# A two-layer streaming encoder: attention heads issued in pairs, normalised before the transpose; mLSTM projections in quarter tiles

**Profile.** The page is one execution under the profiler, slowest core; times in us unless marked ns, Lnnn a source line. Parts: engine busy times, 40 slices in busy tenths (PEclk is TensorE's granted clock), DMA queues, the critical chain, the costliest instruction groups (busy, mean ns, idle before and its releaser), DMA issues.

```text
span 2772.9 us, 40837 instructions
## 1 busy us (share of the span) xinstructions
PE 2708.8 (98%) x17152; PEld 2657.8 (96%) x17152; DVE 1450.7 (52%) x2331; ACT 606.7 (22%) x1276; POOL 926.5 (33%) x430
## 2 busy tenths in 40 slices
PE   8899999999999999999999999999999999999997
PEld 7798899999999999999999988899999999999997
DVE  7966465444444444566955037645444444444566
ACT  4534332000000000044122136522000000000043
POOL 3312033333333333432534220034333333333430
PEclk9999899999999999999999999999999999999999
DMA  4101021111111111112222232311111111111111
GB/s 142 41 24 63 5 82 54 46 46 46 46 46 46 46 46 46 47 46 95 77 89 84 85 122 76 132 38 54 46 46 46 46 46 46 46 46 46 47 46 63
DMA packets 62655, 162.48 MB, mean 59 GB/s; under 512 B 7552, under 2 KB 33152, under 8 KB 61192
## 3 DMA queue, kind: packets, MB, share of 16 engines
q1 hardware_dynamic: 34224, 114.12, 13.2%
q10 hardware_dynamic: 28248, 45.75, 4.7%
HBM read 139.43 MB, written 20.42 MB: 58 GB/s over the span
## 4 chain that ended last, share of the span: by engine, by line
PE 91%; DVE 4%; ACT 3%; issue 1%; ACTq 0%; DMA 0%; DVEq 0%
PE ps L437 29%; PE ps L439 29%; PE ps L438 29%; PE ps L628 1%; PE ps L865 1%; PE ps L658 1%; DVE cs L1523 1%; PE ps L640 0%; DVE uc L1239 0%; PE ps L580 0%; ACT L2042 0%; ACT dw L2022 0%; DVE ss L1301 0%; ACT kw L2027 0%; DVE hb L1567 0%
## 5 line engine op out<-in xcount | busy, mean ns | idle before, releaser
L437 PE MATMUL ps<-xh,wh 128*128 128x352 f32 x3432 | 1119.0, 326 | 21.1 <-DVE xl L963 12.8
L438 PE MATMUL ps<-xl,wh 128*128 128x352 f32 x3432 | 1112.5, 324 | 0.0
L439 PE MATMUL ps<-xh,wl 128*128 128x352 f32 x3432 | 1112.3, 324 | 0.0
L502 POOL TENSOR_TENSOR wh<-raw,seeds 128x1024 fp32r<-128x1024 f32 x199 | 400.7, 2014 | 1654.9 <-PE ps L439 1619.2
L437 PEld LDWEIGHTS ps<-xh,wh 128*128 128x128 f32 x3432 | 649.9, 189 | 24.7 <-issue 16.6
L438 PEld LDWEIGHTS ps<-xl,wh 128*128 128x128 f32 x3432 | 649.8, 189 | 1.7
L439 PEld LDWEIGHTS ps<-xh,wl 128*128 128x128 f32 x3432 | 649.8, 189 | 0.0
L504 POOL TENSOR_TENSOR wl<-raw,wh 128x1024 fp32r<-128x1024 f32 x208 | 527.5, 2536 | 133.1 <-ACT wh L1644 109.4
L1078 DVE TENSOR_TENSOR tmpa<-ps,rstd 128x352 f32<-128x352 f32 x132 | 69.1, 524 | 719.9 <-PE ps L439 711.0
L437 PE MATMUL ps<-hh,wh 128*128 128x352 f32 x1056 | 340.4, 322 | 0.0
L439 PE MATMUL ps<-hh,wl 128*128 128x352 f32 x1056 | 340.0, 322 | 0.0
(11 more groups left out here) (266 smaller groups left out, 2450.2 us busy)
## 6 DMA issues: line engine op xcount, KB each, us to landing
raw<-wstream SPq DMA_DIRECT2D x208, 512.0 KB, 3.6
vod<-stage ACTq DMA_DIRECT2D x72, 128.0 KB, 1.9
vb<-vod ACTq DMA_DIRECT2D x9, 512.0 KB, 3.9
ob<-vod ACTq DMA_DIRECT2D x9, 512.0 KB, 3.8
x<-xT ACTq DMA_DIRECT2D x2, 2112.0 KB, 8.1
xsave<-x ACTq DMA_DIRECT2D x1, 4224.0 KB, 12.6
x<-xsave ACTq DMA_DIRECT2D x1, 4224.0 KB, 14.1
yT<-ybuf SPq DMA_DIRECT2D x6, 704.0 KB, 3.3
```

Of the source, the lines that this page charges most:

```text
L437: pe.matmul(out, whi, mhi, start=first, stop=False)
L438: pe.matmul(out, whi, mlo, start=False, stop=False)
L439: return pe.matmul(out, wlo, mhi, start=False, stop=last)
L502: pool.tensor_tensor(hi, raw[:, r, :], zero, ALU.add).then_inc(hi_made, 1)
```

**Timings so far.**

- median of three runs: 2775.41 us
- profiled execution, its own time: 2774.68 us
- its span: 2772.9 us
- PE busy: 2708.8 us (98%)
- VectorE / ScalarE / GpSimd busy: 1450.7 / 606.7 / 926.5 us
- stretch 195 to 350 us (attention): PE busy 144.93, VectorE 82.61, ScalarE 61.78 us; granted clock 0.89
- stretch 1688 to 1776 us (mLSTM): PE busy 82.90, VectorE 66.04, ScalarE 56.72 us; granted clock 1.00

**Reference program.**

```python
# attention
s = jnp.einsum('...qkgd,...skd->...kgqs', q, k) * (B_HEAD_DIM ** -0.5) + bias     # bias = -slope * distance
p = jax.nn.softmax(jnp.concatenate([s, sink], axis=-1), axis=-1)[..., :-1]
o = jnp.einsum('...kgqs,...skd->...qkgd', p, v)
# mLSTM, one chunk; q and k are block-diagonal projections (4x4 blocks) of uc
s = jnp.einsum('nthd,nshd->nhts', q, k) * dw
num = einsum(s, v) + w_prev * einsum('nthd,nhde->nthe', q, c_m)
h = num / max(|den|, exp(-m_t))
c_new = decay * c_m + einsum('nhs,nshd,nshe->nhde', ws, k, v)
```

**Modification.** Attention: the scores of both key heads alternate matmul by matmul, on rows 0 to 63 and 64 to 127 of the array. Queries are scaled by -0.125/slope when they leave PSUM, so that one VectorE operation adds the distances, scales and takes the maximum; the separate reduction is gone. The probabilities, not the outputs, are divided by their sum, ahead of the transposes. The outputs of both key heads are then made with the values as weights, feature-major, on the two column halves of the array, so that the transposes of outputs are gone. The fills are placed by query block, and the fourth moves ahead of the loop.

mLSTM: the projections are done in quarter tiles (64 rows by 64 columns), with a matching layout of the state and its four transfers in place of one. PSUM banks are dealt anew, so that the key projection waits for six state updates and not for the output's low part. The causal mask is added by GpSimd instead of VectorE, the eight updates come in a row, and loads of the output gate are issued earlier. The RG-LRU gates of tiles 2 and 3 and the transposes of the values move by two units.

```diff
+            def half_tile(a, half, f):
+                return a[64 * half:64 * half + 64, :, f, :]
+            def state_half(a, half, f):
+                at_p = 64 * (half ^ f)
+                return a[at_p:at_p + 64, :, half, :]
+        FILL_A = {0: 4, 1: 6, 4: 9, 5: 11, 6: 12, 7: 13}
+        FILL_B = {0: 5, 1: 7, 3: 8, 4: 10, 7: 14, 8: 15}
+        FILL_BANK = (7, 6, 5, 4) + 12 * (7,)
...
+            def mask(n):
+                pool.wait_ge(ab_in, 16 * (n + 1))
+                pool.tensor_tensor(dw, dw, cmask.to_broadcast([P, H, P]), ALU.add).then_inc(dwm_ready, 1)
...
             def scores(n):
                 for g in range(4):
+                    for kvh in range(2):
+                        half = slice(kvh * HD, (kvh + 1) * HD)
+                        mm = pe.matmul(ps[0:w, 2 * kvh + g // 2, (g % 2) * 256:(g % 2) * 256 + 256],
+                                       qt0[half, g, col:col + w], kt[half, kcol:kcol + 2 * P], start=True, stop=True)
...
             def outputs(n):
+                for kk in range(2):
+                    for kvh in range(2):
+                        half = slice(kvh * HD, (kvh + 1) * HD)
+                        mm = pe.matmul(ps[half, 6, :].rearrange("p (g t) -> p g t", g=4)[:, :, 0:w],
+                                       vtok[:, vslot + kk, half],
+                                       pts[:, kvh, :, :].rearrange("p (g k) t -> p g k t", k=2)[:, :, kk, 0:w],
+                                       start=(kk == 0), stop=(kk == 1))
-            def transpose_o(n):
...
             def attention():
+                for n in range(NQ):
+                    transpose_p(2 * n)
+                    if n + 1 < NQ:
+                        scores(n + 1)
+                    transpose_p(2 * n + 1)
+                    if n in FILL_A:
+                        fill(FILL_A[n])
+                    outputs(n)
+                    if n in FILL_B:
+                        fill(FILL_B[n])
...
-                if u in (12, 14, 17):
+                if u in (12, 14, 19):
...
             def front(n):
+                def project(w, b0):
+                    for h in range(H):
+                        for half in range(2):
+                            rows_h = slice(64 * half, 64 * half + 64)
+                            for f in range(2):
+                                at_p = 64 * (half ^ f)
+                                mm = pe.matmul(ps[at_p:at_p + 64, b0 + half, cols_h], cbd[rows_h, w, 2 * h + f, rows_h],
+                                               uu[rows_h, 2 * h + f, ds(ucol, P)], start=True, stop=True)
+                if n >= 1:
+                    pe.wait_ge(cup_read, 1 + 8 * n - 2)
+                project(1, 2)
+                pe.wait_ge(cup_read, 1 + 8 * n)
+                project(0, 0)
...
             def biased(h):
-                    ins = dve.scalar_tensor_tensor(ss[0:w, kvh, g, :], dist[0:w, var, :], -8.0 * SLOPE[4 * kvh + g],
-                                                   sps, ALU.mult, ALU.add)
+                    ins = dve.tensor_tensor_reduce(ss[0:w, kvh, g, :], dist[0:w, var, :], sps, -8.0 * SLOPE[4 * kvh + g],
+                                                   -3.0e38, ALU.add, ALU.max, sm[0:w, kvh, 0, g:g + 1])
-                step(dve.tensor_reduce(r[0], ss[0:w, kvh, :, :], AX.X, ALU.max))
...
             def shares(h):
-                dve.tensor_tensor(otok[0:w, :, kvh, :], ov, r[5].to_broadcast([w, 4, HD]), ALU.mult).then_inc(o_read, 1)
+                dve.tensor_tensor(ss[0:w, kvh, :, :], ss[0:w, kvh, :, :], r[5].to_broadcast([w, 4, 2 * P]),
+                                  ALU.mult).then_inc(p_ready, 1)
...
             def chunk(n, last, nxt):          # VectorE
                 for u in range(4):
                     update(n, u)
+                for u in range(4, 8):
+                    update(n, u)
+                if nxt is not None and last is not None:
+                    out_low(last)
...
+                if nxt is not None:
+                    weigh(nxt)
                 for h in range(H):
                     step.mark(dve.bn_stats(st[:, 6 * h:6 * h + 6], hb[:, h, :]))
-                    decays(nxt)
```

More of the change, by code:

```diff
@@ L140, in build @@
         ctail = at("ctail", o_vecs + NVEC + 336, [P, KT, 2, 3])
-        assert NVEC + 336 + 48 <= 536
+        qscale = at("qscale", o_vecs + NVEC + 384, [P, 4])
+        assert NVEC + 384 + 4 <= 536
         sqx = at("sqx", m + 4248, [P, 12, TW])
@@ L329, in build @@
         across_done = sem("across_done")
+        ob_read = sem("ob_read")
         arow_sent = sem("arow_sent")
@@ L488, in _ @@
                      B1_GATE + 1: XLN["mix1"] + KT * 2, B1_GATE + 2: XLN["mix1"] + KT * NT}
-            for b in range(NBLK):
+            def mask(n):
+                pool.wait_ge(ab_in, 16 * (n + 1))
+                pool.tensor_tensor(dw[:, :, :], dw[:, :, :],
+                                   cmask[:, :].rearrange("p (o t) -> p o t", o=1).to_broadcast([P, H, P]),
+                                   ALU.add).then_inc(dwm_ready, 1)
+            for b in range(NBLK):
+                if b == B1_OUT + 2:
+                    mask(0)
+                if b == B1_OUT + NW:
+                    for n in range(1, CH):
+                        mask(n)
                 j, r = b % NW, b % NRAW
@@ L616, in fill, with scores @@
                     unit(B0_OUT + j, tt, bank(7)).then_inc(fill_done, 1)
-            def scores(h):
-                n, kvh = h // 2, h % 2
+            def scores(n):
                 col, w = q_cols(n)
@@ L642, in transpose_p, with outputs @@
                 mm.then_inc(pt_done, 1)
-            def outputs(h):
-                n, kvh = h // 2, h % 2
+            def outputs(n):
                 w = q_cols(n)[1]
                 vslot = n if n < NQ - 1 else NQ
[L648 to L651, removed]
+                pe.wait_ge(pt_out, 2 * n + 2)
+                if n >= 1:
                     pe.wait_ge(oh_ready, n)
@@ L676, in attention @@
                 scores(0)
-                scores(1)
                 fill(1)
                 fill(2)
[L680 to L691, removed]
+                fill(3)
+                for n in range(NQ):
[8 more added lines that the diff above has]
+                        fill(FILL_B[n])
             def ffn(layer, b0):
@@ L797, in _ @@
                     pe.wait_ge(m0_in, 16 * 5)
[L798 to L800 removed]
+                if u in (12, 14, 19):
+                    lru_gates((12, 14, 19).index(u))
+                if u == 22:
                     transpose_v()
[L802 removed]
+                if u == 25:
                     pe.wait_ge(v_ready, 3)
@@ L857, in front @@
                 ucol = TP + 3 if n == 0 else TAKEN[n] * P
[L859 to L866, removed]
+                if n >= 1:
+                    pe.wait_ge(cup_read, 1 + 8 * n - 2)
+                def project(w, b0):
+                    for h in range(H):
+                        cols_h = slice(h * P, (h + 1) * P)
+                        for half in range(2):
[4 more added lines that the diff above has]
+                                               uu[rows_h, 2 * h + f, ds(ucol, P)], start=True, stop=True)
                     mm.then_inc(qk_done, 1)
+                project(1, 2)
                 pe.wait_ge(cup_read, 1 + 8 * n)
+                project(0, 0)
                 pe.wait_ge(qk_out, 2 * n + 1)
                 for t in range(KT):
-                    mm = pe.transpose(ps[:, t // 4, (t % 4) * P:(t % 4 + 1) * P], ck[:, t, :], ident[:, :])
+                    mm = pe.transpose(ps[:, 2 + t // 4, (t % 4) * P:(t % 4 + 1) * P], ck[:, 4 * (t % 2) + t // 2, :],
+                                      ident[:, :])
                 mm.then_inc(ktr_done, 1)
                 pe.wait_ge(qk_out, 2 * n + 2)
+                pe.wait_ge(num_read, 1 + 4 * n)
                 for h in range(H):
                     for dk in range(2):
-                        mm = pe.matmul(ps[:, 5, h * P:(h + 1) * P], ck[:, 2 * h + dk, :], cq[:, 2 * h + dk, :],
+                        mm = pe.matmul(ps[:, 5, h * P:(h + 1) * P], ck[:, 4 * dk + h, :], cq[:, 4 * dk + h, :],
                                        start=(dk == 0), stop=(dk == 1))
@@ L921, in chunk @@
                 for u in range(8):
-                    if u == 2 and last is not None:
+                    if u == 2:
+                        if last is not None:
+                            pe.wait_ge(cl_ready, 1 + 2 * last)
+                            transpose_h(last)
+                        if n != 1:
+                            pe.wait_ge(iq_ready, across_count(n, 3))
                         pe.wait_ge(num_read, 1 + 4 * n + 3)
-                        transpose_h(last)
                     if u >= 4:
                         pe.wait_ge(cup_read, 1 + 8 * n + u - 3)
-                    pe.matmul(bank((0, 1, 4, 5)[u % 4], HC + 1), kw[:, u, :], vb[:, u // 2, :],
```

(144 more changed lines are left out.)

74 lines of the change are left out of this document (26 added, 48 removed).

**Outcome.** Change in run time: -1.6%.

The kernel takes 2730.30 us (median of four runs, 2728.37 to 2730.46), against 2775.09 us before: ratio 0.9837, 95% interval 0.982 to 0.9854, 45 us faster. The profiled execution has a span of 2726.6 us, against 2772.9 us.

| stretch | before, us | after, us | difference |
|---|---|---|---|
| start to the first scores | 181.5 | 173.3 | -8.2 |
| attention, first scores to the first unit of the output projection behind it | 173.7 | 143.7 | -30.0 |
| to the first mLSTM projection | 1264.8 | 1263.3 | -1.5 |
| mLSTM, to its last transposes | 168.8 | 162.1 | -6.7 |
| the rest | 984.1 | 984.2 | 0.1 |

A forecast was written before the change was run, and what follows sets the result against it. TensorE was taken to pace attention until a chain through other engines takes over, and a ring through three engines the mLSTM. Savings of 24, 10 and 2 us sum to 36, giving 2739 us; predicted 2740, range 2720 to 2764 us.

The forecast's parts named there:

- 24 us for attention: Attention: 34 us less TensorE work over eight blocks and a bit, with 10 us taken off, leaving 24 us saved.
- TensorE's work in attention: Attention: feature-major outputs save 2 to 3 us per block, overlapping scores about 1.5; together 4 us per block, 34 us.
- Scores, put at 1.5 us per block: Attention: alternating heads should let scores on the two row halves overlap, giving back about 1.5 us per block.
- the ring of scores, maximum, exponentials, division and transposes: Attention: chain of about 12 us per block; TensorE waits for it in blocks with no fill or one; 10 us off.
- the new pass: Attention: dividing probabilities puts a pass over 1024 columns, like the 1.22 us reduction that goes, between exponentials and transposes.
- The mLSTM, forecast as 10 us: mLSTM: key projection under updates (about 2 us), mask off VectorE, later normalising gives some back: 1.2 us per chunk, 10 us.
- The RG-LRU gates and the transposes of the values, issued two units later: Moved gates: may save 2 us of waiting.
- The strongest way to a slower time: Quarter tiles run in turn (mLSTM 36 us more), scores not overlapping, division's ring: about 2790 us; chance of slower 0.08.

**Why the prediction came out right in sum, and which steps missed.**

The forecast was 2740 us within 2720 to 2764; 2730.3 us were measured. The main cause is attention: TensorE's busy time there fell from 161.3 to 121.2 us, and 10.1 us of that came back as waits, so that attention became 30.0 us shorter, of the 46.3 us between the two traces. With attention's matmuls put back to one head at a time (and the new order, scaled queries and division kept) the kernel took 2784.9 us, and the 54.3 us by which attention grew were 52.9 us of TensorE's busy time. That run stepped back further than the change had gone forward, as the old matmuls met the new division and a lower clock. Term by term the forecast had 24 us for attention, 10 for the mLSTM and 2 for the moved gates; the trace has 30.0, 6.7 and 8.2 us. That the sum came within 10 us is in part luck: one error offsets part of the two others, and two of the reasons, told below, held in part or not at all.

*TensorE's work in attention, forecast as 4 us per query block and 34 us in all.* The mechanism was right and the size a little low. Scores of two heads, on two halves of the array's rows, take 2.00 us together against 1.99 us each before. The outputs take 1.94 us for a block against 4.00, and 0.60 us of output transposes are gone: 4.6 us per block at the full clock, and 40 us of busy time in all. One price was not typical: the forecast set a block's outputs before at 3.68 us for one head, "at the lower clock", and 2.00 for the other. Of the 16 output groups of full blocks, 14 took 2.00 us, and only two stood at 1.2 GHz and took 3.68 and 3.67 us. Scores, put at 1.5 us per block, gave 1.98.

*Ten microseconds given back to the ring of scores, maximum, exponentials, division and transposes, which runs through VectorE.* The size came in as forecast, the reason only in part: TensorE's idle time in attention rose from 12.4 to 22.5 us, 13.3 of it in front of transposes that wait for the division. The forecast had these waits in blocks with no fill or one (a fill is a dense unit that does not depend on the block). But 7.5 us are two waits of 3.76 us, each behind a division that took 3.23 instead of 1.22 us beside a GpSimd operation, and one of them stands in a block with two fills. Another 4.9 us are a wait of the first output-projection unit for the low part of attention's outputs, which no term of the forecast had. And the division costs more than its waits. With it left out, the kernel took 2712.1 us, 18 us less: 10 us of waits and 8 us of TensorE's busy time, as the granted clock of attention, a share of TensorE's full speed, rose from 0.90 to 0.97. The forecast held the new pass equal to the 1.22 us reduction that went. With the separate reduction and unscaled queries put back, the kernel took 2736.2 us, 6 us more (the intervals of the two ratios overlap, but attention took 6.9 us longer in the trace), so the joint operation by itself is a small part of the result.

*The mLSTM, forecast as 10 us, 1.2 us per chunk, because the key projection would run under the state updates.* The trace gives 6.7 us, and this step failed in its reason. The key projection starts 0.7 us before the updates end, but before the change it ran beside updates too, so that was nothing new. What became short are the projections themselves: both take 1.98 us together, 64 quarter-tile instructions, against 1.95 and 2.19 us and a wait of 0.49 us between them, because the four quarters work at the same time. With the same quarter tiles in an order that puts four on one quarter in a row, and with all the new waits in place, they took 4.54 us, a chunk took 18.36 us where it took 17.78 before the change, the kernel took 2749.4 us, and the mLSTM took 182.0 us, more than the 168.8 us of before. The Trainium skill says the same of the array in "TensorEngine Tiling (Array Packing)", section Tiling Modes: different tiles can load weights and multiply in parallel; these two runs agree, 1.98 against 4.54 us.

The size was two errors that partly cancel. The seven later chunks gave 14.2 us, 2.0 per chunk and not 1.2. The first two took 7.3 us more, which the forecast left out: TensorE stands still in them for 11.5 instead of 5.8 us, and the granted clock is 0.88 instead of 1.00. There the trace shows VectorE operations of four columns, 0.17 us when undisturbed, that take 1.88 and 1.18 us while GpSimd splits weights and adds a mask; the mask on GpSimd, 1.27 us instead of 0.69, on the chain of the first chunk; and ScalarE held for 3.42 us, against 1.67, by four transfers of the state in place of one. These were read from the trace alone; how much each of them costs was not tried apart. Moving the mask off VectorE, a gain in the forecast, had a price in the later chunks too: one of these short operations takes 0.92 to 1.17 us beside the mask on GpSimd, and the period is 15.8 to 16.0 us; in the last two periods these operations are undisturbed, and the period is 15.3 us.

*The RG-LRU gates and the transposes of the values, issued two units later, forecast as 2 us.* TensorE's wait for the third tile's convolution, 8.0 us in one piece in the kernel before, fell to 0.3 us.

```profile
PE ps L580 <- DVE uc L1239: 8.2, 2, 8.0
```

With the gates back in their old place alone, the wait returned (7.9 us) and the kernel took 2734.0 us, 3.7 us more by the medians and 6.5 us by the profiled spans, and attention began 8.3 us later. The term was sized too low.

*The strongest way to a slower time, quarter tiles and scores one after another, at 2790 us.* It did not come about. Its mLSTM part was priced at 36 us against before; the run with the quarter tiles in turn shows 13.2 us (182.0 against 168.8), as a pair of projections took 4.54 us and not the 8.8 us that the forecast had.

What stays open: whether the alternation of the heads is needed. With all of one head's matmuls ahead of the other's, in one uninterrupted row, scores took 2.96 us, outputs stayed at 1.94, and the kernel took 2728.6 us, no slower (as in the kernel before, whose first block issued both heads' scores in one row and took 2.96 us). The shares of scores, outputs and transposes in the 30 us were not separated by a run.

**What to carry to other kernels.**

Where small matmuls use half or a quarter of the array, order them so that neighbours use different parts, and read from the trace whether they overlap: the time of the group, not of one instruction, shows it. For the quarter tiles here the order decided (1.98 against 4.54 us); for the two heads' halves it changed the scores by 0.96 us per block and the kernel's time not at all. A gain on TensorE comes through until the chain through the next engine takes over, so count TensorE's busy and idle time in that stretch apart. A wait that lasts costs again behind it if the clock falls, so the work on the chain between two matmul groups, here one pass over the probabilities, can be worth almost twice its waits (18 us against 10).

**What the runs showed of the hardware that was not expected.**

VectorE and GpSimd hold each other up. After the change, GpSimd's splitting of weights and VectorE's work in attention, each from its timeline:

```profile
201.91 3.28 POOL L528 TENSOR_TENSOR wh<-raw,seeds 128x1024 fp32r<-128x1024 f32 x1 [1.57 <-PE ps L451]
205.27 2.34 POOL L530 TENSOR_TENSOR wl<-raw,wh 128x1024 fp32r<-128x1024 f32 x1
```

```profile
201.83 1.62 DVE L1387 TENSOR_TENSOR xl<-ga,xh 128x1408 fp32r<-128x1408 f32 x1
...
203.86 1.36 DVE L1370 TENSOR_TENSOR sm<-sm 128x4 f32<-128x4 f32 x1
...
205.46 3.23 DVE L1372 TENSOR_TENSOR ss<-ss,sm 128x1024 f32<-128x1024 f32 x1
```

The division, 1.22 us when undisturbed, is recorded from 0.19 us after the start of a GpSimd operation that ends at 207.61 us, and ends itself at 208.69, 1.08 us later: it stood until GpSimd was done and then ran. An addition of four columns stood in the same way until 205.22, as the GpSimd operation ahead of it ended at 205.19. That operation itself took 3.28 us, against 1.89 at 195.97 us, beside the VectorE operation on 1408 columns. The same happens 20 us later, and these are the two waits of 3.76 us behind which TensorE's clock falls (a mean of 0.81 from 208 to 230 us and 0.73 from 230 to 245). The Trainium skill has this in "SBUF — State Buffer": by its section Who interferes with whom, a VectorE instruction with two SBUF inputs contends with a GpSimd instruction that reads SBUF. By its Summary of rules for kernel authors, the second one to issue is fully blocked until the first finishes. The rows agree with both.

The operation of VectorE that also keeps the maximum costs hardly more here than the one that doesn't: 0.416 us for 128x256 out of PSUM, with its 0.08 us reading of the accumulator beside the next operation, against 0.413 us.
